# Modulation matrix loaded ahead of the small vectors, x by GpSimd's queue, first barrier removed

## The edit

SyncE issues c and the identity first, then the first eight matrix tiles, then the small vectors, then the other eight tiles. x is issued by GpSimd; so are ffn_norm_2's gain and the narrow columns of w_in, which come after the scaling of x. c is turned alone into another bank, and ScalarE reads it there. The other vectors are turned behind x and copied by VectorE after its sixteenth row. The barrier is gone; ScalarE loads the table of the root right after silu. The mean of squares is taken after the eighth row instead of the seventh. In the quarters VectorE makes the low halves of h one row earlier, and TensorE waits for one pair of chunks at a time.

```diff
--- before.py
+++ after.py
@@ -161,22 +161,7 @@
         evac_act = S("evac_act")
         evac_dve = S("evac_dve")
         ENG = ("pe", "act", "dve")
-        stage_sem = {e: S(f"stage_{e}") for e in ENG}
-        stage_no = {e: 0 for e in ENG}
         T_ADA = 24 * 8
-
-        def stage_end(eng, key):
-
-            eng.drain().then_inc(stage_sem[key], 1)
-            stage_no[key] += 1
-            for e in ENG:
-                if e != key:
-                    eng.wait_ge(stage_sem[e], stage_no[key])
-
-        def wait_stage(eng, n, keys=ENG):
-
-            for e in keys:
-                eng.wait_ge(stage_sem[e], n)
 
         class Chain:
 
@@ -188,9 +173,6 @@
                 ins.then_inc(self.sem, 1)
                 self.n += 1
                 self.eng.wait_ge(self.sem, self.n)
-
-
-        ST_LOAD = 1
 
 
         ADA_PARTS, LEAD = 4, 3
@@ -296,6 +278,7 @@
 
         SB_NORM, DIL_NORM, DIL_FIRST = 0, 40, 48
         STEPS, GATE_STEP = 128, 96
+        c_rows = region(big, 3 * P, P)[0:DC]
         GL_DECAY, GL_HEADS, GL_SCORES, GL_CHUNKS, GL_NORM, GL_OUT = 72, 80, 89, 97, 105, 110
         FIRST_ORDER = []
         for first_j in range(32):
@@ -375,9 +358,15 @@
                 sp.dma_start(raw[:, t % 8], src).then_inc(landed[t % 8], 16)
 
 
-            sp.dma_start(ident[:], I["consts"][:, C_ID:C_ID + P]).then_inc(S("small_landed"), 16)
+            def ada_part(part, k):
+                return w_ada_v[:, k, 0:2, part * COLS:(part + 1) * COLS]
+
+            r1 = lambda name, k: I[name].rearrange("(k p) -> k p", p=P)
+            sp.dma_start(c_rows, r1("c", 16)).then_inc(S("stored"), 16)
+            sp.dma_start(ident[:], I["consts"][:, C_ID:C_ID + P]).then_inc(S("stored"), 16)
+            for k in range(8):
+                load(k, ada_part(0, k))
             vrows = region(big, 0, 3 * P)
-            r1 = lambda name, k: I[name].rearrange("(k p) -> k p", p=P)
             rows = [(0, 0, "b_ada", 96), (1, 0, "norm1_gain", 16), (1, 16, "norm2_gain", 16), (1, 32, "mix_norm_2", 16),
                     (1, 48, "ple_norm_2", 16), (1, 64, "conv_b_2", 8), (1, 72, "b_rec_gate_2", 8),
                     (1, 80, "b_in_gate_2", 8), (1, 88, "lru_lambda_2", 8),
@@ -387,15 +376,6 @@
                 sp.dma_start(vrows[at:at + k, tile_no * P:(tile_no + 1) * P], r1(name, k)).then_inc(S("small_landed"), 16)
             sp.dma_start(vrows[96:128, P:2 * P], I["conv_w_2"].rearrange("w (k p) -> (w k) p", p=P))\
               .then_inc(S("small_landed"), 16)
-            sp.dma_start(gain_ffn2[:].rearrange("p (g r) -> p g r", g=4), I["ffn_norm_2"].rearrange("(g p r) -> p g r", g=4, r=4))\
-              .then_inc(S("small_landed"), 16)
-
-            sp.dma_start(xres[:], I["x"].rearrange("(b p) n -> p b n", p=P)).then_inc(S("x_landed"), 16)
-
-
-            def ada_part(part, k):
-                return w_ada_v[:, k, 0:2, part * COLS:(part + 1) * COLS]
-
             def ada_src(k, w):
                 return w_ada_wide[:, k, bass.ds(w, 1)].rearrange("p w h n -> p (w h) n")
 
@@ -404,7 +384,7 @@
 
             def lead_src(part, i):
                 return in_src(2 * part + i % 2, (i // 2) * COLS)
-            for k in range(16):
+            for k in range(8, 16):
                 load(k, ada_part(0, k))
             for part in range(1, ADA_PARTS):
                 seen = 0
@@ -492,7 +472,7 @@
                 sp.wait_ge(evac_dve, 2 + n_ple + 2 * g + 2)
                 sp.dma_start(out.rearrange("(b p) n -> p b n", p=P)[:, :, g * COLS:(g + 1) * COLS],
                              xres[:, :, g * COLS:(g + 1) * COLS]).then_inc(S("stored"), 16)
-            sp.wait_ge(S("stored"), 64)
+            sp.wait_ge(S("stored"), 96)
 
 
 
@@ -540,9 +520,10 @@
                 pool.dma_start(dst, src).then_inc(S(name), 16)
 
 
-            wait_stage(pool, ST_LOAD)
+            fetch("x_landed", xres[:], I["x"].rearrange("(b p) n -> p b n", p=P))
+            pool.wait_ge(S("norm_xn"), 2)
+            fetch("x_landed", gain_ffn2[:].rearrange("p (g r) -> p g r", g=4), I["ffn_norm_2"].rearrange("(g p r) -> p g r", g=4, r=4))
             fetch("side1_landed", side1, w_in_v[:, :, A_COL:A_COL + 16])
-            pool.wait_ge(S("norm_xn"), 2)
             fetch("sbc_landed", region(xf, X_SBC, 3 * P), I["consts"][:, C_U:C_U + 3 * P])
             pool.wait_ge(S("sb_out"), SB_HEADS)
             for j in range(2):
@@ -814,14 +795,9 @@
                     ins = mm(bank[7][:, TB * n:(TB + 1) * n], ones[0:1, 0:P], bias, start=True, stop=True)
                 ins.then_inc(S("side_done"), 1)
 
-            pe.wait_ge(S("small_landed"), 16 * 20)
+            pe.wait_ge(S("stored"), 32)
+            nc.tensor.transpose(bank[1][:, 0:DC], c_rows, ident[0:DC, 0:DC]).then_inc(S("vec_T"), 1)
             pe.wait_ge(S("ones_set"), 4)
-            nc.tensor.transpose(bank[0][:, 0:96], vrows[0:96, 0:P], ident[0:96, 0:96])
-            nc.tensor.transpose(bank[0][:, 96:224], vrows[:, P:2 * P], ident[:])
-            nc.tensor.transpose(bank[0][:, 224:248], vrows[0:24, 2 * P:3 * P], ident[0:24, 0:24])\
-                .then_inc(S("vec_T"), 1)
-            stage_end(pe, "pe")
-
 
             def ada_columns(done, n, src, at=6):
 
@@ -844,17 +820,22 @@
                     ins = nc.tensor.transpose(bank[4 + k % 4][:, b * P:(b + 1) * P], xn[:, b, k * P:(k + 1) * P], ident[:])
                 ins.then_inc(S("norm_T"), 1)
             pe.wait_ge(S("norm_h"), DC)
+            pe.wait_ge(S("small_landed"), 16 * 18)
+            nc.tensor.transpose(bank[0][:, 0:96], vrows[0:96, 0:P], ident[0:96, 0:96])
+            nc.tensor.transpose(bank[0][:, 96:224], vrows[:, P:2 * P], ident[:])
+            nc.tensor.transpose(bank[0][:, 224:248], vrows[0:24, 2 * P:3 * P], ident[0:24, 0:24])\
+                .then_inc(S("vec_T"), 1)
             ada_columns(16, 0, acc[:, 0])
             for part in range(1, ADA_PARTS):
-                pe.wait_ge(S("norm_lo"), 2 * part)
                 seen = 0
                 for i, is_product in enumerate(PART_ORDER):
                     if is_product:
+                        pe.wait_ge(S("norm_lo"), 2 * part - 1 + seen % 2)
                         lead_product(lead_tile(part, i), part - 1, seen)
                         seen += 1
                 ada_columns(lead_tile(part + 1, 0), part, acc[:, part % 2])
-            pe.wait_ge(S("norm_lo"), 8)
             for i in range(6):
+                pe.wait_ge(S("norm_lo"), 7 + i % 2)
                 lead_product(t_last + i, 3, i)
 
             def evacuated(n):
@@ -1521,9 +1502,10 @@
                 act.wait_ge(S("side_done"), no)
 
 
-            act.wait_ge(S("vec_cols"), 1)
-            A(silu_c[:], vec[:, V_C:V_C + 16], ACT.Silu).then_inc(S("silu_c"), 1)
-            stage_end(act, "act")
+            act.wait_ge(S("ones_set"), 4)
+            act.wait_ge(S("vec_T"), 1)
+            A(silu_c[:], bank[1][:, 0:DC], ACT.Silu).then_inc(S("silu_c"), 1)
+            A(rows[:, 8:9], ones[:, 0:1], ACT.Sqrt)
             act.wait_ge(S("x_landed"), 16)
             norm_stats([bhi[:].rearrange("p k n -> p (k n)")[:, 0:D], blo[:].rearrange("p k n -> p (k n)")[:, 0:D]])
             act.wait_ge(S("x_scale"), 1)
@@ -2149,10 +2131,7 @@
             V.memset(seed[:, 1:2], 0.0).then_inc(evac_act, 2)
             V.memset(seed[:, 2:3], 0.0).then_inc(evac_dve, 2)
             V.memset(seed[:, 3:4], 0.0).then_inc(S("mod_done"), 2)
-            dve.wait_ge(S("vec_T"), 1)
-            V.tensor_copy(vec[:], bank[0][:, 0:V_ALL]).then_inc(S("vec_cols"), 1)
             dve.wait_ge(S("silu_c"), 1)
-            stage_end(dve, "dve")
 
             def ada_rows(t, r, k, sums):
 
@@ -2190,12 +2169,15 @@
 
             for k in range(16):
                 ada_rows(k, 0, k, acc[:, 0])
-                if k == 6:
+                if k == 7:
                     dve.wait_ge(S("norm_ss"), 2)
                     V.tensor_scalar(stat[:, 2:4], stat[:, 0:2], 1.0 / D, EPS, ALU.mult, ALU.add).then_inc(S("norm_var"), 1)
                 if k == 8:
                     dve.wait_ge(S("norm_std"), 1)
                     V.reciprocal(stat[:, 6:8], stat[:, 4:6]).then_inc(S("x_scale"), 1)
+            dve.wait_ge(S("vec_T"), 2)
+            V.tensor_copy(vec[:], bank[0][:, 0:V_ALL]).then_inc(S("vec_cols"), 1)
+            dve.wait_ge(S("vec_cols"), 1)
 
             def gain_eff(key, scale, gain):
                 V.scalar_tensor_tensor(geff[:], modt[:, scale:scale + 16], 1.0, vec[:, gain:gain + 16], ALU.add, ALU.mult)\
@@ -2430,8 +2412,8 @@
                         ada_rows(t, 0, i - seen, acc[:, part % 2])
                     if i == 1:
                         lead_store(part - 1)
-                    if i in (4, 5):
-                        lead_lo(part - 1, i - 4)
+                    if i in (3, 4):
+                        lead_lo(part - 1, i - 3)
             lead_store(3)
             split_item(t_last, 0, 18, 0)
             lead_lo(3, 0)
```

## The program it belongs to

```python
mod = jax.nn.silu(c) @ w_ada[l] + b_ada[l]          # c: 2048, w_ada: 2048 x 12288
shift1, scale1, gate1, shift2, scale2, gate2 = jnp.split(mod[:, None, :], N_MOD, axis=-1)
h = rms_norm(x, norm1_gain[l]) * (1 + scale1) + shift1
x = x + gate1 * mixing_sublayer(h, w_in[l], ...)    # begins with proj = h @ w_in
h = rms_norm(x, norm2_gain[l]) * (1 + scale2) + shift2
x = x + gate2 * swiglu(h, w_ffn_in[l], w_ffn_out[l])
# second block: attention, recurrence, experts, a gated addition
```

## The kernel as it stood

| | |
|---|---|
| median of three runs | 2917.1 us |
| the profiled execution: time, span | 2916.19 us, 2914.2 us |
| PE busy | 2805.2 us (96%) |
| DVE busy | 1939.2 us (67%) |
| ACT busy | 1480.6 us (51%) |
| POOL busy | 16.6 us (1%) |
| chain that ended last, PE share | 88% |
| chain that ended last, DVE share | 6% |

### Its profile

The page is one execution under the profiler, slowest core; times in us unless marked ns, Lnnn a source line. Parts: engine busy times, 40 slices in busy tenths (PEclk is TensorE's granted clock), DMA queues, the critical chain, the costliest instruction groups (busy, mean ns, idle before and its releaser), DMA issues.

```text
span 2914.2 us, 37396 instructions
## 1 busy us (share of the span) xinstructions
PE 2805.2 (96%) x12693; PEld 2290.4 (79%) x12693; DVE 1939.2 (67%) x2223; ACT 1480.6 (51%) x1825; POOL 16.6 (1%) x27
## 2 busy tenths in 40 slices
PE   3699999999999999999999999999899999999999
PEld 2587877688888788888888888788788887878787
DVE  6867866677777745554554575766554558989884
ACT  3356454444444544344434456544454447777773
POOL 0000000000000000000000000000000000000000
PEclk9799999999999999999999999999999999999999
DMA  9976877678888566556566575555255569999984
GB/s 333 363 220 220 280 232 248 195 240 281 283 288 279 185 193 193 190 185 196 188 194 189 189 194 145 155 158 178 74 207 187 186 217 358 359 360 361 362 288 137
DMA packets 347808, 676.95 MB, mean 232 GB/s; under 512 B 24280, under 2 KB 114832, under 8 KB 347168
## 3 DMA queue, kind: packets, MB, share of 16 engines
q1 hardware_dynamic: 346048, 669.29, 69.1%
q0 software_dynamic: 1632, 5.95, 0.7%
HBM read 673.04 MB, written 2.10 MB: 232 GB/s over the span
## 4 chain that ended last, share of the span: by engine, by line
PE 88%; DVE 6%; ACT 2%; issue 2%; DMA 0%; ACTq 0%; DVEq 0%
PE bank L751 27%; PE bank L753 27%; PE bank L752 27%; DVE big L2166 2%; DVE wlo L2211 1%; PE bank L780 1%; PE bank L831 1%; ACT whi L1442 0%; DVE wlo L2081 0%; PE bank L1137 0%; PE bank L1008 0%; DMA raw<-in_w_in 0%; PE bank L1359 0%; PE bank L789 0%; PE bank L1223 0%
## 5 line engine op out<-in xcount | busy, mean ns | idle before, releaser
L751 PE MATMUL bank<-whi,ahi 128*128 128x512 f32 x2400 | 957.5, 399 | 38.9 <-DVE wlo L2211 25.9
L753 PE MATMUL bank<-whi,alo 128*128 128x512 f32 x2400 | 940.6, 392 | 0.0
L752 PE MATMUL bank<-wlo,ahi 128*128 128x512 f32 x2400 | 939.8, 392 | 0.0
L2069 DVE TENSOR_TENSOR wlo<-raw,whi 128x1024 fp32r<-128x1024 f32 x540 | 652.5, 1223 | 391.6 <-ACT whi L1436 386.5
L1436 ACT ACTIVATE whi<-raw 128x1024 fp32r<-128x1024 f32 x540 | 566.4, 1059 | 453.5 <-PE bank L753 397.0
L751 PEld LDWEIGHTS bank<-whi,ahi 128*128 128x128 f32 x2400 | 454.2, 189 | 139.7 <-issue 36.4
L753 PEld LDWEIGHTS bank<-whi,alo 128*128 128x128 f32 x2400 | 453.6, 189 | 97.2
L752 PEld LDWEIGHTS bank<-wlo,ahi 128*128 128x128 f32 x2400 | 454.9, 190 | 91.6 <-issue 0.7
L2211 DVE TENSOR_TENSOR wlo<-raw,whi 128x1024 fp32r<-128x1024 f32 x280 | 341.0, 1222 | 200.6 <-ACT whi L1429 198.0
L1429 ACT ACTIVATE whi<-raw 128x1024 fp32r<-128x1024 f32 x280 | 295.1, 1059 | 322.5 <-PE bank L753 258.5
L751 PE MATMUL bank<-whi,bhi 128*128 128x512 f32 x944 | 370.7, 393 | 0.0
(11 more groups left out here) (487 smaller groups left out, 1750.9 us busy)
## 6 DMA issues: line engine op xcount, KB each, us to landing
raw<-in_w_in SPq DMA_DIRECT2D x296, 512.0 KB, 4.5
raw<-in_w_ada SPq DMA_DIRECT2D x192, 512.0 KB, 5.2
raw<-in_w_ffn_in SPq DMA_DIRECT2D x352, 256.0 KB, 3.4
raw<-in_w_expert_gate SPq DMA_DIRECT2D x128, 512.0 KB, 4.6
raw<-in_w_expert_up SPq DMA_DIRECT2D x128, 512.0 KB, 5.6
raw<-in_w_expert_down SPq DMA_DIRECT2D x128, 512.0 KB, 6.0
raw<-in_w_ffn_out SPq DMA_DIRECT2D x88, 512.0 KB, 4.1
raw<-in_w_out SPq DMA_DIRECT2D x64, 512.0 KB, 4.9
```

The source lines that it names most:

```text
L751: mm(o, shi[:, kc, T], whi[:, s, c], start=st, stop=False)
L752: mm(o, shi[:, kc, T], wlo[:, s, c], start=False, stop=False)
L753: ins = mm(o, slo[:, kc, T], whi[:, s, c], start=False, stop=en)
L2069: V.tensor_tensor(wlo[:, t % 4], raw[:, t % 8], whi[:, t % 4].bitcast(F32), ALU.subtract)\
```

## A guess before measuring

VectorE was taken to bound the first 140 us, with DMA close behind and TensorE nearly always busy afterwards. 4.5 to 6 us kept from the start plus 2 us at the products gave 6.5 to 8 us: 2909.7 us, range 2904.5 to 2914.

## On the chip

About level: a run takes 0.26% less time than it did.

With the change the kernel takes 2907.47 us (median of seven runs, 2906.23 to 2912.55), and the kernel before, run beside it, 2915.88 us (seven runs, 2914.49 to 2917.4). The ratio is 0.9974 with a 95% interval of 0.9966 to 0.9983, so it is faster by 8.4 us between the medians, and by 5 to 10 us by the interval.

What follows compares the result with a forecast made beforehand.

Steps and rivals of the forecast that it cites:

- the first matrix row at 6 us: At the start, matrix tiles issued at about 2 us instead of 8.81 let VectorE multiply its first row at 6 us, before 17.50.
- the scaling of x 8 us earlier: The ninth matrix row comes about 8 us earlier and releases the scaling of x at about 23 us instead of 31.06.
- 4.5 to 6 us left once x is turned: Of the 8 us gained at the scaling of x, some 4.5 to 6 stay after vectors and narrow columns enter the path.
- the prediction's two terms: Added behind the scaling of x: turning and copying vectors, about 1.5 us; loading narrow columns, 2 to 3 us beyond the turning.
- The strongest way to the other side: The narrow columns' small pieces take 18 us instead of 7.5, holding VectorE until 46 us; kernel 2919 us; slower given 0.07.
- 2 us from products that begin after half of the modulation: At the stretch's end, products begin after half of a modulation that takes from 44.70 to 48.74 us: 2 us more gained.

## Afterwards

### Why the prediction was right, and which of its steps were not

The prediction was 2909.7 us, in a range of 2904.5 to 2914, with 0.72 for faster by over 0.2%. Measured were 2907.5 us and a ratio of 0.9974 (0.9966 to 0.9983): faster, in the range, 2.2 us below the point. That the sum came out so close is partly luck: the gain at the start was smaller than forecast, and a term that the prediction didn't have made up for it.

**The main cause.** In the kernel before SyncE spends its first 8 us on issuing small loads, and the DMA engines are busy for only 0.10 of the first 9 us; x and the modulation matrix come behind. In the changed kernel a large transfer runs at the same time, and the share is 0.72. From 9 to 18 us the share is 1.00 before and 1.03 after, so an estimate of what the start can gain is the idle time that was filled, (0.72 - 0.10) x 9 = 5.6 us; the scaling of x in its norm, which waits for x and for VectorE's ninth matrix row, came 5.63 us earlier. With this earlier start alone, without the pairwise waits, the kernel took 2911.67 us beside 2916.02 us, a gain of 4.35 us. The pairwise waits alone (TensorE begins a product once one pair of the chunks of h has its low half, instead of both) took it to 2913.12 us, a gain of 2.90 us. Both together gave 8.4 us.

**"The matrix first" and "x by the other queue" are not the cause by themselves.** With x issued by SyncE ahead of the matrix the kernel took 2907.0 us, as good as with the second queue. With the small loads ahead of the matrix again, and only x running beside them, it took 2909.4 us, which the runs don't tell from 2907.5. What counts is that one of the two large transfers fills the time in which the small ones are issued.

**The barrier.** No kernel was run that removes it alone. In the trace of before, past the barrier, VectorE waits another 6.50 us for its first matrix tile and ScalarE 4.88 us for x, so the barrier didn't end the last wait of either.

**Step missed: the first matrix row at 6 us.** It came at 10.34 us (12.71 with the small loads ahead of the matrix, 10.98 with x ahead of it on SyncE's queue). The prediction gave x half of the bandwidth and let only the later tiles suffer from it. x took about four fifths of what was moved, and the first tile suffered too. The DMA queues of the changed kernel from 5 to 10 us, x's first and the matrix's second (packets, MB, share of 16 engines):

```profile
q0 software_dynamic: 197, 1.61, 79.0%
q1 hardware_dynamic: 191, 0.36, 20.4%
```

The two queues moved nearly the same number of packets, but those of x were about 8 KB each and those of the matrix about 2 KB. x needed 10.4 us to land beside the matrix and 7.7 us ahead of it.

**Step missed: the scaling of x 8 us earlier.** It was 5.63 us. The prediction left out what moving the small loads does to the tiles behind them: SyncE took 9.12 us to issue the first eight tiles, then 7.5 us for the small loads, so the ninth tile was issued at 18.32 us and its row began at 24.04, after a wait of 1.72 us.

**Step too high: 4.5 to 6 us left once x is turned.** 2.88 us were left. Added up, the prediction's two terms, 1.5 us for the vectors and 2 to 3 for the narrow columns, are 3.5 to 4.5 us, and leave 3.5 to 4.5 of the 8, not 4.5 to 6. The path cost less than that: from the scaling to VectorE's next row 13.59 us instead of 10.84, so 2.75 us more. The narrow columns did land last there, after 7.7 us, but VectorE stood for them only from 37.74 to 38.67 us, 0.93 us. Another 1.05 us is the turning of x itself, which ended 11.22 us behind the start of the scaling instead of 10.17, and the runs don't show why. The strongest way to the other side, a landing of 18 us, did not occur.

**Missing term: the quarters were 2.13 us shorter, which isn't shown to be the change's doing.** The quarters are the stretch in which the matrix tiles are interleaved with the first products; each ends with a gain, the factor that VectorE makes for h. The prediction held VectorE to be without slack and moved the stretch as a block. But between the first gain and the second VectorE had waited 1.6 us for the columns into which TensorE turns its sum, and 0.5 us for a high half. Those columns ran at half clock in the profiled execution of before (granted clock 0.50, 3.57 us); with the whole change they ran at 0.68 and took 2.71 us, and with the earlier start alone at 1.00 and took 1.94 us. So part of this term lies in where the clock was low in the one execution that was profiled; the rest isn't traced. In the profiles it made up for the start that was too small: 2.88 + 2.13 = 5.01 us at the last gain.

**Step right: 2 us from products that begin after half of the modulation.** The first product followed the last gain by 5.07 us in the kernel before and in the one with the earlier start alone, and by 3.10 us in all four kernels with pairwise waits: 1.97 us.

**What is left.** The medians give 8.4 us, with an interval of 5 to 10. The trace puts 2.88 + 1.97 = 4.85 us of it down to the change; the 2.13 us of the quarters hang in part on the clock, and behind the last gain TensorE's clock adds or takes more from one execution to the next, as told below. How much of this is in each median can't be read from one profile per kernel.

### What to carry to other kernels

Read the DMA share of the first microseconds: a queue full of tiny loads left the transfers idle here while it was issued, and either of the two large loads that were needed anyway, on the same queue in front or on another, filled the gap. Then follow the earlier data through each later release, since an order that helps the first tile can delay the ninth, and a load that is issued late can end the next wait. Where a consumer waits for a whole set of pieces but begins with one of them, a wait for each piece is worth the time that the rest takes to make, here 1.97 us. And before a shorter stretch is put down to a change, compare the granted clock in it: the same sixteen small products took 1.94 us at full clock and 3.57 us at half.

### What the runs showed of the hardware

**At one place of the work TensorE's clock fell in some executions and not in others.** Sixteen small products turn the sum over the fifth column group of the modulation matrix into columns. Behind them the profiled execution of the change ran at half clock (1.2 instead of 2.4 GHz) for a while; its windows of TensorE alone (stretch, length, PE busy, PE clock, DMA share, GB/s):

```profile
255.85:265.85 10.00, 8.77 (x45) 1.00 0.84 264
267.85:277.85 10.00, 10.00 (x42) 0.84 0.48 154
```

The kernel before, at the same place in the work, with the same busy time ahead of it:

```profile
264.00:274.00 10.00, 8.77 (x45) 1.00 0.83 261
276.00:286.00 10.00, 10.00 (x49) 1.00 0.48 156
```

From these columns to those of the sixth group took 102.00 us with the fall (266.05 to 368.05) and 100.41 us without it (274.20 to 374.61). The kernel with the pairwise waits alone showed the fall too (101.99 us); the profiles with the earlier start alone, with x issued by SyncE, and with the small loads in front did not (100.4 us each), though the last two have the pairwise waits and the earlier start. So the profiled execution of the change lost 1.6 us by this fall, and the fall isn't tied to either edit; whether the median execution has it isn't shown.

**How long TensorE stays at half clock behind the last gain also differs.** There it idles for some microseconds in every kernel and begins the last six product tiles of the interleaved stretch at half clock. In the same view, the clock of the kernel before was still at 0.63 of full speed in the mean here:

```profile
146.00:148.00 2.00, 2.00 (x8) 0.63 0.99 354
```

In the kernel after it rose sooner behind its first product:

```profile
137.00:139.00 2.00, 2.00 (x8) 0.76 0.00 0
```

The first of these windows ends 6.2 us behind the first product, the second 4.2 us. From the first product to VectorE's first row of the fifth group took 22.21 us before and 21.01 us after, but 22.23 us in the kernel with x on SyncE's queue, which has the pairwise waits too; so that 1.2 us isn't shown to be an effect of theirs.

**An issue took longer while many transfers were under way.** The first eight matrix tiles took SyncE 9.12 us to issue in the changed kernel, 1.14 us each in the mean and 4.43 us for the seventh alone, where a single tile issued at 41.18 us took 0.37 us. The eighteen small loads that follow cost 0.25 to 1.15 us each, 7.5 us together (10.82 to 18.28).
